# Early value halves, one key and query sequence, conditioning products in retention and a split last tile, in a diffusion step on eight cores

## The edit

Three things are changed. At the start, the first value weight half is loaded beside the keys' and its product for 8 tiles (vpart) is made ahead of the second half of the hT chunks, kept in SBUF as float32 and added later; keys of 7 tiles instead of 6 accumulate early; keys and the first queries form one written-out sequence, with the squares of the first 16 tiles summed by ScalarE. The 32 later mod products leave attention for fixed places in retention heads 1 to 5, with a slot of their own (15), and the retention weights are loaded at the head's beginning. At the end, the last tile is made in two halves of 256 columns, and the last four rows' roots are made by ScalarE instead of by VectorE steps.

```diff
     def start_slot():
         n = nstart[0]
         nstart[0] += 1
-        return (4, 5, 6, 0, 1)[n % 5] if n < 10 else (4, 5, 6)[n % 3]
+        return (4, 5, 6, 2, 3)[n % 5]
...
     kpair = P.pair("w_in", win_idx(2048), 7)
-    P.add("tabs")
-
-    KO = 6
+    vpair = [P.load("w_in", win_idx(2560), 0)]
+
+    KO = 7
     kuse = [None] * 8
 
     def mods_to(n):
         while 48 - len(modq) < n:
-            mod_step(P.bank(6 + len(modq) % 2), start_slot())
-
-    vpair = None
-    mods_to(2)
-    P.add("modulate", 0)
-    for c in range(8):
-        if c < 7:
-            mods_to(2 * c + 4)
-            P.add("modulate", c + 1)
-        if c == 6:
-            vpair = P.pair("w_in", win_idx(2560), 0)
-            for t in range(8, 10):
-                P.add("xload", t)
-        for t in range(KO):
+            mod_step(P.bank(7), start_slot())
+
+    def k_chunk(c, lo=0, hi=KO):
+        for t in range(lo, hi):
             if c == 0:
                 kuse[t] = P.bank(t, 1, 1)
                 P.held.add(t)
             P.add("pmm", kpair, t, kuse[t], 2 * c, 2)
+
+    for c in range(4):
+        P.add("modulate", c)
+    P.add("tabs")
+    for c in range(4):
+        k_chunk(c, 0, KO - 1)
+    P.vpart = {}
+    for t in range(8):
+        P.vpart[t] = P.bank(6 + t % 2, 0, 1)
+        P.add("vpart", vpair[0], t, P.vpart[t])
+        P.read(vpair[0], P.vpart[t])
+    for c in range(4):
+        k_chunk(c, KO - 1)
+    for c in range(4, 8):
+        mods_to(2 * c + 2)
+        P.add("modulate", c)
+        if c > 4:
+            k_chunk(c - 1)
+    vpair.append(P.load("w_in", win_idx(2560) + 1, 1))
+    for t in range(8, 10):
+        P.add("xload", t)
+    k_chunk(7)
...
+    def xp_trans(t):
+        P.xtr[t] = (P.pool(ALLB, 0, 1), P.pool(ALLB, 1, 0))
+        P.add("xtrans", t, *P.xtr[t])
+
+    def kq_seq():
+        banks = list(ALLB)
+        zorder = [("k", t) for t in range(8)] + [(0, t) for t in range(8)] + [("k", t) for t in range(8, NT)] + [(0, t) for t in range(8, NT)]
+        uses = P.zuse = dict(enumerate(kuse[:KO]))
+        nxt = [KO]
+
+        def project(n=1):
+            for _ in range(n):
+                i = nxt[0]
+                nxt[0] += 1
+                role, t = zorder[i]
+                pair = kpair if role == "k" else q0pair
+                uses[i] = P.pool(banks, 1, 1, hold=True)
+                P.add("pmm", pair, t, uses[i], 0, 16)
+                for ld in pair:
+                    P.read(ld, uses[i])
+
+        def scale(i):
+            P.add("zrstd", i // 2)
+            for a in range(2):
+                P.add("zscale", i + a, zorder[i + a][1], zorder[i + a][0])
+
+        def transpose(i):
+            role, t = zorder[i]
+            u = P.pool(banks)
+            P.ztr[i // 2] = u
+            (P.kuse if role == "k" else P.quse[role])[t // 2] = u
+            P.add("ztrans", i, t, u, role)
+
+        values = {0: (0,), 1: (1, 2), 2: (3,), 3: (4,), 4: (5,), 5: (6,), 6: (7,), 12: (8,), 14: (9,), 16: (10,), 17: (11,)}
+        ahead = {4: 1, 5: 1, 6: 1, 7: 1, 8: 1, 9: 1, 10: 1, 11: 1, 13: 1, 15: 1, 16: 1, 17: 1, 19: 1, 20: 1, 21: 1, 22: 1}
+        project()
+        for i in range(24):
+            if i >= 3 and i % 2 == 1:
+                transpose(i - 3)
+            P.add("zfront", i, zorder[i][1], uses[i], zorder[i][0])
+            P.release(uses[i].b)
+            if i >= 2 and i % 2 == 0:
+                scale(i - 2)
+            for t in values.get(i, ()):
+                v_tile(t)
+            if i == 7:
+                xp_trans(8)
+                xp_trans(9)
+            if i == 9:
+                xp_trans(10)
+                xp_trans(11)
+                for k in range(16):
+                    P.add("modulate_p", k)
+            project(ahead.get(i, 0))
+            if i in (4, 5):
+                P.add("xnorm", i + 4)
+                P.add("xload", i + 6)
+            if i == 7:
+                P.add("xnorm", 10)
+                P.add("xnorm", 11)
+            if i == 8:
+                P.add("ones")
+                P.add("cache")
+            if i in (19, 20, 21, 22):
+                P.ckuse[i - 19] = P.pool(banks)
+                P.add("cktrans", i - 19, P.ckuse[i - 19])
+            if i >= 22:
+                if i == 22:
+                    banks[:] = [5, 6, 7]
+                yield
+        scale(22)
+        yield
+        transpose(20)
+        yield
+        transpose(22)
+        nz[0] = 24
...
+    kq = kq_seq()
+    next(kq)
...
@@ -444,8 +491,9 @@
 
     P.vr = {}
 
-    def v_gen(h, s, banks, step):
-        ld = P.load("w_in", win_idx(5120 + 256 * h), s)
+    def v_gen(h, s, banks, step, ld=None):
+        if ld is None:
+            ld = P.load("w_in", win_idx(5120 + 256 * h), s)
...
@@ -467,26 +515,23 @@
         for h in range(2):
             for x in v_gen(h, 2 + h, [5, 6, 7], 8):
                 yield x
-            if len(modq):
-                mod_step(P.pool([5, 6, 7]), 4)
-                yield 0.8
 
     P.add("rtab")
     attn = attn_gen()
     for _ in range(4):
         for _ in range(2):
             next(attn)
-        next(q0, None)
-    for _ in q0:
+        next(kq, None)
+    for _ in kq:
         pass
     for g in range(4):
         if g < 3:
-            fill = proj_gen(qpairs[g + 1], range(NT), g + 1, [5, 6, 7], mods=(0, 1, 3, 5, 6, 8, 10), step=4)
-            ft = 12 * 3.46 + 6 * 0.45 + 7 * 0.8 + 3.2
+            fill = proj_gen(qpairs[g + 1], range(NT), g + 1, [5, 6, 7], step=4)
+            ft = 12 * 3.46 + 6 * 0.45 + 3.2
             n = 88 if g == 0 else 104
             weave(itertools.islice(attn, n), n, fill, ft)
         else:
-            weave(attn, 104 + 8, v01(), 2 * 20.9 + 1.6)
+            weave(attn, 104 + 8, v01(), 2 * 20.9)
         if g < 2:
             qpairs[g + 2] = P.pair("w_in", win_idx(512 * (g + 2)), 2 - 2 * (g % 2))
     P.nunits = nun[0]
...
 
+    kq_load, v_load, g_load = {}, {}, {}
+    mod_after = {1: (("q", 0), ("q", 1), ("q", 2), ("g", 0), ("g", 2), ("g", 3), ("g", 5))}
+    for h in (2, 3, 4, 5):
+        mod_after[h] = (("q", 0), ("q", 1), ("v", 0), ("v", 5), ("v", 10), ("g", 2), ("g", 5))[0:7 if h < 3 else 6]
+
+    def mod_at(h, *where):
+        if where in mod_after.get(h, ()):
+            mod_step(P.pool(RB), 15)
+            yield 0.9
+
     def rproj_gen(h):
-        ld = P.load("w_in", win_idx(3072 + 256 * h))
+        if h == 0:
+            kq_load[0] = P.load("w_in", win_idx(3072))
+        if h >= 2:
+            v_load[h] = P.load("w_in", win_idx(5120 + 256 * h))
+        g_load[h] = P.load("w_in", win_idx(7168 + 256 * h))
+        if h + 1 < 8:
+            kq_load[h + 1] = P.load("w_in", win_idx(3072 + 256 * (h + 1)))
+        ld = kq_load[h]
         for nb in range(3):
             u = P.pool(RB, 0, 1)
             P.kr[h, nb] = u
@@ -519,40 +581,39 @@
             P.add("rq", h, nb, ld, u)
             P.read(ld, u)
             yield 3.46
+            for x in mod_at(h, "q", nb):
+                yield x
         if h == 0:
             P.add("build_dc")
-        for x in two_mods(h):
-            yield x
         if h >= 2:
-            for x in v_gen(h, None, RB, 16):
+            for t, x in enumerate(v_gen(h, None, RB, 16, v_load[h])):
                 yield x
-        for c6 in range(2):
+                for x in mod_at(h, "v", t):
+                    yield x
+        ld = g_load[h]
+
+        def kz(c6):
             u = P.pool(RB, 1, 1)
             P.kz[h, c6] = u
             P.add("kz", h, c6, u)
-            yield 0.4
-        if h == 2:
-            for x in two_mods(h):
+
+        kz(0)
+        yield 0.4
+        for i in range(6):
+            e, nb = i // 3, i % 3
+            u = P.pool(RB, 0, 1)
+            P.sg[h, e, nb] = u
+            P.add("rg", h, e, nb, ld, u)
+            P.read(ld, u)
+            yield 3.46
+            if i == 0:
+                kz(1)
+                yield 0.4
+            for x in mod_at(h, "g", i):
                 yield x
-        ld = P.load("w_in", win_idx(7168 + 256 * h))
-        for e in range(2):
-            for nb in range(3):
-                u = P.pool(RB, 0, 1)
-                P.sg[h, e, nb] = u
-                P.add("rg", h, e, nb, ld, u)
-                P.read(ld, u)
-                yield 3.46
-        for x in two_mods(h):
-            yield x
-
-    def two_mods(h):
-        for _ in range(2 if h in (1, 2) else 0):
-            if len(modq):
-                mod_step(P.pool(RB), None)
-                yield 0.9
 
     def rproj_time(h):
-        return 12 * 3.46 + 0.8 + (20.9 if h >= 2 else 0.0)
+        return 12 * 3.46 + 0.8 + (20.9 if h >= 2 else 0.0) + 0.9 * len(mod_after.get(h, ()))
 
     held_last = []
...
-        if h == 1:
+        if h == 5:
             assert not modq
             P.add("mod_rows")
-        elif h == 2:
+        elif h == 6:
...
         for t in range(4):
-            u = P.bank(4 + t)
-            P.add("dlast", b, t, lds, u)
```

(194 more changed lines are left out.)

26 lines of the change are left out of this document (13 added, 13 removed).

## What the kernel has to compute

```python
def layer(x, mod, ...):
    sh_a, sc_a, g_a, sh_f, sc_f, g_f = jnp.split(mod, 6, axis=-1)      # mod = silu(c) @ w_mod + b_mod
    h = rms_norm(x, norm_a) * (1.0 + sc_a) + sh_a
    mix, k_a, v_a, s_f, s_b = token_mixer(h, w_in, ...)
    x = x + g_a * mix
    h = rms_norm(x, norm_f) * (1.0 + sc_f) + sh_f
    x = x + g_f * swiglu(h, w_g, w_u, w_d)
    return x, k_a, v_a, s_f, s_b

def token_mixer(h, w_in, ...):
    z = h @ w_in
    q_a, k_a, v_a, q_r, k_r, v_r, g_r, gate_a, gate_r = jnp.split(z, IN_OFFSETS, axis=-1)
    q_a, k_a = rms_norm per head of q_a, k_a (times q_norm, k_norm), then rope_2d for the latent tokens
    o_a = block_attention(q_a, concat(ctx_k, k_a), concat(ctx_v, v_a))     # context tokens: own k, v alone
    o_r, s_f, s_b = bidir_retention(q_r, k_r, v_r, log_g_f, log_g_b, s0_f, s0_b)   # chunks of 128
    o_r = normalise(o_r) * ret_norm * silu(g_r)
    merged = sigmoid(gate_a) * (o_a @ w_ba) + sigmoid(gate_r) * (o_r @ w_br)
    return merged @ w_out, k_a, v_a, s_f, s_b

y = rms_norm(layer(...), final_norm)
```

## The kernel as it stood

| | |
|---|---|
| time, median of 3 runs | 3562.64 us (3556.4 to 3568.48) |
| profiled execution, its own time | 3557.62 us |
| span of the profiled core (core 2, the slowest) | 3556.4 us |
| spans of the 8 cores | 3521.7 to 3556.4 us |
| PE busy | 3337.0 us (94%) |
| DVE, ACT busy | 1088.1 us (31%), 723.0 us (20%) |
| chain that ended last | PE 86%, DMA 9%, DVE 2%, issue 2%, ACT 1% |

### One profiled run, no edit

One profiled execution on the slowest core, in us unless ns is written; L12 is line 12 of the kernel. 1 busy time (PEld: TensorE's weight loads), 2 busy tenths in 40 slices (PEclk: granted clock), 3 DMA queues, 4 the chain that ended last, 5 costly groups with the idle time before them and its releaser, 6 DMA issues.

```text
span 3556.4 us, 51564 instructions; the slowest of 8 cores (3521.7 to 3556.4 us)
## 1 busy us (share of the span) xinstructions
PE 3337.0 (94%) x19356; PEld 1719.1 (48%) x19697; DVE 1088.1 (31%) x2727; ACT 723.0 (20%) x1454; POOL 182.2 (5%) x346
## 2 busy tenths in 40 slices
PE   2599899989999998999999999999999999999998
PEld 2244566755665553444444444444444444444443
DVE  1255455226566653111111353110121011210113
ACT  3223566632222220000000132100010000000001
POOL 0000000000000000000000000000000000000000
PEclk9888999999999999999999999999999999999999
DMA  9852555435532348533322948998899998999975
GB/s 206 166 103 53 105 109 97 78 62 104 114 64 53 68 99 169 128 61 64 62 57 57 242 185 178 197 170 153 153 170 206 171 167 143 160 219 173 170 142 131
DMA packets 86802, 462.89 MB, mean 130 GB/s; under 512 B 11232, under 2 KB 28576, under 8 KB 35232
## 3 DMA queue, kind: packets, MB, share of 16 engines
q0 software_dynamic: 51168, 348.15, 57.0%
q1 hardware_dynamic: 35392, 111.43, 9.2%
HBM read 759.66 MB, written 48.01 MB: 227 GB/s over the span
## 4 chain that ended last, share of the span: by engine, by line
PE 86%; DMA 9%; DVE 2%; issue 2%; ACT 1%; DVEq 0%; SPq 0%; POOL 0%; ACTq 0%; POOLq 0%
PE pbk L1216 25%; PE pbk L1076 17%; PE pbk L1238 12%; PE pbk L1170 9%; PE pbk L993 6%; PE pbk L1068 4%; PE pbk L1195 4%; PE pbk L1051 2%; DMA sb_xsl<-x 2%; DMA sb_wsl<-w_mod 2%; PE pbk L1025 2%; DMA sb_wsl<-w_g 1%; DMA sb_wsl<-w_in 1%; DMA sb_wsl<-w_out 1%; PE pbk L1248 1%
## 5 line engine op out<-in xcount | busy, mean ns | idle before, releaser
L1216 PE MATMUL pbk<-sb_hT,sb_wsl 128*128 128x512 bf16 x4139 | 908.0, 379 | 6.8 <-DMA sb_wsl<-w_g 2.3
L1076 PE MATMUL pbk<-sb_hT,sb_wsl 128*128 128x512 bf16 x2998 | 678.6, 381 | 17.5 <-DVE sb_orS L1500 6.5
L1216 PEld LDWEIGHTS pbk<-sb_hT,sb_wsl 128*128 128x128 bf16 x4224 | 413.1, 98 | 500.4 <-issue 3.0
L1076 PEld LDWEIGHTS pbk<-sb_hT,sb_wsl 128*128 128x128 bf16 x3072 | 300.8, 98 | 363.2 <-issue 21.8
L1238 PE MATMUL pbk<-sb_wsl,sb_hid 128*128 128x512 bf16 x1897 | 416.3, 379 | 2.1
L1497 DVE TENSOR_TENSOR sb_hid<-pbk,sb_su 128x512 bf16<-128x512 f32 x132 | 91.1, 691 | 776.0 <-PE pbk L1216 776.0
L993 PE MATMUL pbk<-sb_wsl,sb_hT 128*128 128x512 bf16 x1106 | 301.4, 416 | 19.8 <-DVE sb_hT L1494 9.7
L1238 PEld LDWEIGHTS pbk<-sb_wsl,sb_hid 128*128 128x128 bf16 x1936 | 189.4, 98 | 228.4
L1265 ACT ACTIVATE sb_pT<-pbk 128x512 bf16<-128x512 f32 x416 | 230.4, 598 | 126.1 <-PE pbk L1025 97.6
L1265 ACT ACTIVATE sb_su<-pbk 128x512 bf16<-128x512 f32 x132 | 78.8, 597 | 787.2 <-PE pbk L1216 787.2
L1497 DVE TENSOR_TENSOR sb_tB<-pbk,sb_bcg 128x512 f32<-128x512 f32 x96 | 65.9, 687 | 427.0 <-PE pbk L1238 362.6
(11 more groups left out here) (155 smaller groups left out, 2346.6 us busy)
## 6 DMA issues: line engine op xcount, KB each, us to landing
sb_wsl<-w_g POOLq DMA_DIRECT2D x66, 1024.0 KB, 21.3
sb_wsl<-w_u POOLq DMA_DIRECT2D x66, 1024.0 KB, 21.0
sb_wsl<-w_d POOLq DMA_DIRECT2D x60, 1024.0 KB, 9.2
sb_wsl<-w_in POOLq DMA_DIRECT2D x57, 1024.0 KB, 9.8
sb_wsl<-w_mod POOLq DMA_DIRECT2D x48, 1024.0 KB, 10.8
sb_x<-x SPq DMA_DIRECT2D x12, 1024.0 KB, 6.9
x1s<-sb_x SPq DMA_DIRECT2D x12, 1024.0 KB, 4.8
sb_x<-x1s SPq DMA_DIRECT2D x12, 1024.0 KB, 36.9
```

The lines of the kernel that those rows point to most:

```text
L1076: ins = mm(pbk[u.b][:], lhsT=wv(ld, 16, 256)[:, k, c0:c0 + 128], rhs=hT[:, k, b * 512:(b + 1) * 512], start=k == 0, stop=k == 15)
L1216: ins = mm(pbk[u.b][:], lhsT=wv(ld, 16, 256)[:, k, e * 128:(e + 1) * 128], rhs=hT[:, k, b * 512:(b + 1) * 512], start=k == 0, stop=k == 15)
```

## Expected

The prediction took the start as bound by transfers and retention by TensorE. It summed +48 (retention) -20 (start) -4 (end) -7 (attention) to +17 us, forecasting 3578 us, range 3532 to 3618, slower 0.56.

## Measured

The edit cost 0.93% of the run time.

The changed kernel is slower: its ratio to the kernel before is 1.0093, with a 95% interval of 1.0061 to 1.0125, which on 3557.2 us (the median of before beside it) is 33 us, or about 3590 us. The medians as they stand are 3605.47 and 3557.2 us; some executions of the changed kernel were disturbed, and the ratio leaves those out. The profiled execution took 3601.73 us.

The account below looks back on a forecast made before the run.

Parts of the forecast that it names:

- The waits in retention: Retention heads 1 to 5: moved products wait for loads through one slot, about 18 us in head 1, about 50 us later.
- The discount on them: Retention: some 20 of 68 us of stalls fall on time TensorE waits today or are overestimated, leaving 48 us.
- The start: Before the first score: early value and key matmuls fill TensorE's idle time and the value-pair wait ends earlier; 20 us gain.
- the 25 us that it added up: Start: some 17 us of matmuls put into idle time and some 8 us from an earlier end of the value-pair wait.
- VectorE takes part back: Start: VectorE's work per tile stays nearly the same and reduces the full 25 us to a booked 20 us.
- Attention: Attention stage: the mod products leave, saving 6.7 us of weight waits, booked as 7 us; their TensorE time only moves.
- The end: Tail after the last matmul: half a tile and a short ScalarE chain save about 4 us.
- The way named for a faster kernel: Retention loses under 10 us because woven loads are served soon enough, and the start gains 25: about 3535 us, faster 0.27.

## Looking back

### Why the prediction had the right sign and too small a sum

The forecast was 17 us slower, 3578 us (its sum on 3562.6 us gives 3580); measured were 33 us, about 3590 us, inside the stated range of 3532 to 3618 us. That the total came within 16 us is partly luck: the start was forecast 10 us too good and the retention stage 19 us too good, and attention gained 13 us more than was forecast.

Main cause of the outcome, shown: 32 conditioning products in retention heads 1 to 5 wait for their weights, 56.3 us together. With the places unchanged but one load for all of them (most of the conditioning is then wrong) the kernel took 0.992 of the time before instead of 1.0093, and the retention stage 600.1 us instead of 667.3; with the products and the order of the head's loads back as before the kernel was at 0.9973 and retention at 582 us. The DMA engines were 0.55 busy over the stage, so their capacity as a whole was not the limit, but they were full while a late load stood behind three others: with the same bytes issued further apart no wait was longer than 6.3 us.

Term by term:

- The waits in retention. The forecast counted 68 us of stalls: 18 in head 1, then 14, 11, 8 and 8 us at the beginnings of heads 2 to 5 and 2 to 3 us more inside each. The changed kernel shows 56.6 us on its slowest core: 11.7 in head 1 and 14.2, 15.6, 7.8 and 7.1 us at the four beginnings, with 0.2 us inside the heads. The mechanism was the one forecast: a slot that is refilled only after its product, a load alone taking 8.6 to 10.5 us, one behind three others 22.9 us, which is four times the 5.7 us that the forecast gave each. The Trainium skill, "DMA: Bandwidth & Descriptors", Queues, rings and completion order, says that on each DMA engine descriptors are consumed in ring order; by that rule a late request is taken up after those ahead of it, and the trace of the GpSimd queue agrees (22.9 us behind three, 8.6 to 10.5 us alone).
- The discount on them, which failed. The forecast took 20 us off, down to 48, since some stalls would fall on time in which TensorE waits anyway or were overestimated. Overestimated they were, by 12 us. But the stage is 67.2 us longer than with the waits removed, for 56.3 us of waits (means of cores 4 to 7), so each microsecond of waiting cost 1.19 (1.06 and 1.15 in two kernels with the loads issued in other orders). On core 7 the idle time was 56.1 us longer than with one load, for 57.4 us of waits, so next to nothing of them fell on time in which TensorE waited anyway. The rest is a term that the forecast did not have: after a wait TensorE works at the lower level of its clock. The stage has 74 us at 1.2 GHz, where it has 17 us without the waits, and the same instructions keep TensorE busy for 589.6 us instead of 575.0 (core 7).
- The start. The forecast booked a gain of 20 us; 9.5 us came (298.7 to 289.2 us until the first score, cores 4 to 7), and start and end together were worth 10 us with the products back. Over the kernels with the same start it was 6.4 to 11.3 us. The early value halves did fill idle time: TensorE works 19.9 us of the 20 from 100 us on. Two steps failed. The forecast read the 32.9 us that the load of the value pair takes as a wait that could end earlier, but TensorE had stood idle for all loads of w_in together, the value pair's included, for only 6.0 us (core 7, from 100 us to the first score). And of the 25 us that it added up it let VectorE take back 5: the waits for w_mod fell from 16.8 to 8.9 us, that for ScalarE's hT from 9.5 to 2.5 us and those for w_in to nothing, but the waits for keys and queries scaled by VectorE rose from 9.4 to 20.9 us. "VectorE takes part back" was right and booked too low.
- Attention. The forecast said that the products' TensorE time only moves and took 7 us of waits off. TensorE's time did only move: the 23 products that left attention kept it busy for 21.7 us there and, without waits, for 21.9 us in retention (core 7), 0.94 us each in both. Too small was what left with them. Attention fell by 36.2 us and retention grew by 16.2 us for the products, so the move alone was worth 20 us. The waits for w_mod in attention had been 6.4 to 12.0 us on cores 4 to 7, mean 9.3; the forecast took one core's 6.7. On core 7 all idle time of attention fell from 26.3 to 14.5 us, and on cores 4 and 5, whose attention fell by 43 and 40 us, the waits were 12 us. Why retention grew by less than the products' busy time was not tried.
- The end. The forecast booked 4 us; from the first VectorE step behind the last matmul to the last scaling it is 3.2 us instead of 6.5, so 3.3 us came. That the whole part behind retention is shorter by 3.3 us as well is luck: it is 2219.2 to 2226.0 us long (means of cores 4 to 7) in kernels that share the new end. The chain before has 14 small VectorE steps, not 13.

The sum with the measured sizes is +67.2 + 16.2 - 36.2 - 9.5 - 3.3 = +34.4 us, the +34.3 us of the spans. The forecast's +48 - 20 - 4 - 7 = +17 us had too much gain at the start (10 us), too little in attention with the move (13 us) and too little loss by the waits in retention (19 us).

The way named for a faster kernel, retention losing under 10 us by its loads, did not come. With each later product's load issued right behind the product before, and the head's second and third weight load issued later, two thirds of the kernel's loss went: it took 1.0032 of the time before, with 31 to 44 us of waits left. The kernel with one load shows what a change without waits would be at best: 28 us faster than before. More than one slot for these weights was not tried.

### What to carry to other kernels

A buffer that is refilled only after its reader has run sets a least distance between its uses: one whole transfer, here 9 to 13 us, and more whenever other loads are in the same queue. Before moving small work to a stage with free DMA bandwidth, lay the distance between the uses beside the landing time of one load, and find what is issued right ahead of each: an average of 0.55 hid stretches in which the DMA engines were full. Putting one load first only hands the delay to the next one if that cannot be issued before the burst.

### What the runs showed of the hardware

A long wait costs more than its length. Two stretches of the changed kernel around the wait that ended at 853.8 us, and one at the same time in the kernel with the head's loads issued further apart (busy us and number of instructions of PE, PEld, DVE, ACT and POOL, then the granted clock, the DMA share and GB/s):

```profile
840.00:860.00 20.00, 6.16 (x52) 3.04 (x53) 2.77 (x6) 1.42 (x4) 0.53 (x1) 0.66 0.79 137
860.00:880.00 20.00, 18.23 (x163) 10.86 (x161) 9.62 (x20) 4.63 (x11) 0.53 (x1) 0.91 0.48 104
```

```profile
840.00:860.00 20.00, 18.96 (x217) 15.87 (x216) 11.78 (x40) 3.02 (x8) 2.08 (x4) 1.00 0.65 105
```

TensorE had worked 6.16 of 20 us and was granted 0.66 on average, a mixture of 2.4 and 1.2 GHz; where it worked 18.96 us it kept 1.00. The Trainium skill, "TensorE: Matmul & The Clock Gate", HAM oscillation, says that a wait for DMA between pieces of work sends the array back to its slow clock and that the next piece starts cold; by that rule every head's beginning would pay, and the trace agrees: on core 1 the clock stood at half from 844.5 to 858.1 us and from 940.0 to 957.1 us, around the two longest waits, and the half clock in the stage was 74 us, where it was 17 us with one load.

There was a third level as well. On the four cores of one die of the changed kernel the granted clock stood at 0.81 for 147 us before and in early attention (0.80 over this stretch of core 1, beside 0.96 on core 7), and not later at the same load:

```profile
220.00:396.00 176.00, 162.31 (x946) 83.79 (x944) 92.33 (x187) 73.79 (x188) 2.13 (x4) 0.80 0.24 50
396.00:600.00 204.00, 197.81 (x1735) 124.49 (x1733) 116.21 (x264) 138.24 (x276) 3.17 (x6) 1.00 0.20 41
```

Before, cores 2 and 3 showed it for 154 and 157 us, and in the profiled executions of three later kernels no core did. It makes a core's way to the first score some 10 us longer (300.7 us on core 1, 290.2 us on core 7) and its attention some 12 us (404.1 and 391.7 us) and falls on kernels with and without the change, so it is compared on cores that are free of it. What sets it off stays open.
